# A two-layer hybrid encoder step on one core: another order of the copies and subtractions that feed the gate products

## What was changed

It moves operations in the lists of ScalarE and VectorE and adds or drops none (one list of names, `MIX_ACT`, gives the numbers that the waits count). In the softmax loop the splits of T1, T3, T4 and S2 come one to two units later. At step 0 ScalarE does the copies "a" and "u2" later, "u2" behind the sigmoid table load and gate C11, and VectorE does the normalisation of the last head first. In steps 1 to 11 ScalarE does gate C11 before the copy "u2"; VectorE does `gate_sum` C11 behind `branch_low(i, 0)` and `unit_low(i + 1, "A11")`, and `gate_sum` C12 behind `unit_low(i + 1, "S2")` and `branch_low(i + 1, 1)`. The splits of y2 to y5 stand together. TensorE's and GpSimd's own lists are the same.

```diff
--- before.py
+++ after.py
@@ -84,7 +84,7 @@
 
 NMIX = 12
 MIX_PE = ["A11", "A12", "S2", "S1", "S3", "br1", "A22", "S4", "br0"]
-MIX_ACT = ["a", "u2", "C11", "u3", "C22", "C21", "C12"]
+MIX_ACT = ["a", "C11", "u2", "u3", "C22", "C21", "C12"]
 MIX_DVE = []
 for i in range(NMIX):
     MIX_DVE += ([(i - 1, "m0")] if i else []) + ([(i - 1, "h0")] if i and (i - 1) % 3 else [])
@@ -1968,27 +1968,25 @@
                         if n - 2 - half in MLA_FIRST[1:] and MLA_GROUPS[MLA_FIRST.index(n - 2 - half) - 1] is not None:
                             denominators(MLA_FIRST.index(n - 2 - half) - 1, half)
 
-                    if n in (5, 8, 19, 21, 23, 29):
+                    if n in (5, 8, 19, 22, 25, 31):
                         if n == 5:
                             act.wait_ge(sv_ev[0], at(sv_ev, l, 4))
                         if n == 8:
                             act.wait_ge(outs[0], at(outs, l, 160))
                         if n >= 19:
-                            act.wait_ge(s_mm[0], at(s_mm, l, {19: 18, 21: 18, 23: 22, 29: 30}[n]))
-                        token_high({5: "B11", 8: "B21", 19: "T2", 21: "T1", 23: "T3", 29: "T4"}[n])
-                    if n in (11, 13, 26):
-                        unit_high(0, {11: "A11", 13: "A12", 26: "S2"}[n])
+                            act.wait_ge(s_mm[0], at(s_mm, l, {19: 18, 22: 18, 25: 22, 31: 30}[n]))
+                        token_high({5: "B11", 8: "B21", 19: "T2", 22: "T1", 25: "T3", 31: "T4"}[n])
+                    if n in (11, 13, 28):
+                        unit_high(0, {11: "A11", 13: "A12", 28: "S2"}[n])
                 denominators(HEADS, 0)
-                keep_sum(0, "a")
                 unit_high(0, "S1")
                 denominators(HEADS, 1)
                 unit_high(0, "S3")
-                keep_sum(0, "u2")
+                keep_sum(0, "a")
                 token_high("y0")
                 token_high("y1")
                 branch_high(0, 1)
                 branch_high(0, 0)
-                unit_high(0, "A22")
                 act.preload_act_table_set(TABLE_SIGMOID)
                 def out_high(h, k):
 
@@ -2005,11 +2003,13 @@
                     f(hT_hi[:, k, :], hT[:, k, :], ACT.Copy).then_inc(h_hi[0], 1)
 
                 gate(0, "C11")
+                keep_sum(0, "u2")
+                unit_high(0, "A22")
+                unit_high(0, "S4")
                 keep_sum(0, "u3")
-                unit_high(0, "S4")
                 token_high("B22")
+                unit_high(1, "A11")
                 gate(0, "C22")
-                unit_high(1, "A11")
                 unit_high(1, "A12")
                 unit_high(1, "S1")
                 unit_high(1, "S3")
@@ -2018,26 +2018,17 @@
                 unit_high(1, "S2")
                 unit_high(1, "A22")
                 gate(0, "C12")
+                unit_high(1, "S4")
+                for k in range(2, 6):
+                    token_high(f"y{k}")
                 for i in range(1, NMIX - 1):
                     keep_sum(i, "a")
-                    if i == 1:
-                        unit_high(1, "S4")
-                        token_high("y2")
-                        token_high("y3")
                     branch_high(i, 0)
-                    if i > 1:
-                        unit_high(i + 1, "A11")
-                        unit_high(i + 1, "A12")
+                    unit_high(i + 1, "A11")
+                    unit_high(i + 1, "A12")
+                    gate(i, "C11")
                     keep_sum(i, "u2")
-                    if i == 1:
-                        token_high("y4")
-                        token_high("y5")
-                    gate(i, "C11")
-                    if i == 1:
-                        unit_high(i + 1, "A11")
                     keep_sum(i, "u3")
-                    if i == 1:
-                        unit_high(i + 1, "A12")
                     unit_high(i + 1, "S1")
                     unit_high(i + 1, "S3")
                     gate(i, "C22")
@@ -2045,17 +2036,16 @@
                     branch_high(i + 1, 1)
                     gate(i, "C21")
                     unit_high(i + 1, "A22")
-                    if i == 1:
-                        token_high("y6")
                     gate(i, "C12")
                     unit_high(i + 1, "S4")
                     if i == 1:
+                        token_high("y6")
                         token_high("y7")
                 i = NMIX - 1
                 keep_sum(i, "a")
                 branch_high(i, 0)
+                gate(i, "C11")
                 keep_sum(i, "u2")
-                gate(i, "C11")
                 h_high(0)
                 out_high(0, 0)
                 out_high(0, 1)
@@ -2612,11 +2602,12 @@
                         sample_weights(n + 1)
                     if n - 4 in MLA_FIRST[1:]:
                         normalise(MLA_FIRST.index(n - 4) - 1)
-                    if n in (8, 12, 20, 22, 24, 30):
-                        token_low({8: "B11", 12: "B21", 20: "T2", 22: "T1", 24: "T3", 30: "T4"}[n])
-                    if n in (12, 14, 27):
-                        unit_low(0, {12: "A11", 14: "A12", 27: "S2"}[n])
+                    if n in (8, 12, 20, 23, 26, 32):
+                        token_low({8: "B11", 12: "B21", 20: "T2", 23: "T1", 26: "T3", 32: "T4"}[n])
+                    if n in (12, 14, 29):
+                        unit_low(0, {12: "A11", 14: "A12", 29: "S2"}[n])
                 normalise(HEADS - 1)
+                normalise(HEADS)
 
                 def halves(ap):
                     return ap.rearrange("p (h n) -> p h n", h=2)
@@ -2633,53 +2624,45 @@
 
                 unit_low(0, "S1")
                 unit_low(0, "S3")
-                normalise(HEADS)
+                token_low("y0")
                 gate_sum(0, "C11")
-                token_low("y0")
                 token_low("y1")
                 branch_low(0, 1)
                 branch_low(0, 0)
                 unit_low(0, "A22")
+                unit_low(0, "S4")
                 gate_sum(0, "C22")
-                unit_low(0, "S4")
                 token_low("B22")
                 unit_low(1, "A11")
                 unit_low(1, "A12")
                 merged(0, 1)
-                gate_sum(0, "C12")
                 unit_low(1, "S1")
                 unit_low(1, "S3")
                 branch_low(1, 1)
+                gate_sum(0, "C12")
                 unit_low(1, "S2")
                 unit_low(1, "A22")
+                unit_low(1, "S4")
                 for i in range(1, NMIX - 1):
                     merged(i - 1, 0)
+                    branch_low(i, 0)
+                    unit_low(i + 1, "A11")
+                    gate_sum(i, "C11")
                     if i == 1:
-                        unit_low(1, "S4")
-                        token_low("y2")
-                        token_low("y3")
-                    gate_sum(i, "C11")
-                    branch_low(i, 0)
-                    if i == 1:
-                        token_low("y4")
-                        token_low("y5")
-                    unit_low(i + 1, "A11")
-                    if i > 1:
-                        unit_low(i + 1, "A12")
+                        for k in range(2, 6):
+                            token_low(f"y{k}")
+                    unit_low(i + 1, "A12")
                     gate_sum(i, "C22")
-                    if i == 1:
-                        unit_low(i + 1, "A12")
                     unit_low(i + 1, "S1")
                     unit_low(i + 1, "S3")
                     merged(i, 1)
-                    gate_sum(i, "C12")
                     unit_low(i + 1, "S2")
                     branch_low(i + 1, 1)
+                    gate_sum(i, "C12")
                     unit_low(i + 1, "A22")
+                    unit_low(i + 1, "S4")
                     if i == 1:
                         token_low("y6")
-                    unit_low(i + 1, "S4")
-                    if i == 1:
                         token_low("y7")
                 i = NMIX - 1
                 merged(i - 1, 0)
```

## The computation

```python
def token_mixers(xn, pos, p, hist):
    ...
    u_pool, c_q, c_kv, k_r, q_sb, k_sb, v_sb, gate_pre = split_cols(xn @ p["w_in"], IN_SPLITS)
    ...
    y_mla = sweep_queries(attend_mla, q, pos, k_mla, v_mla, k_pos).reshape(B, L, MLA_HEADS * MLA_V)
    ...
    g = jax.nn.sigmoid(gate_pre).reshape(B, L, N_BRANCH, D_MODEL)
    h = (g[:, :, 0] * (y_pool @ p["w_br_pool"])
         + g[:, :, 1] * (y_mla @ p["w_br_mla"])
         + g[:, :, 2] * (y_sb @ p["w_br_sb"]))
    return h @ p["w_out"], state
```

## Baseline

| | |
|---|---|
| median of 3 runs | 1355.79 us (1354.02 to 1359.26) |
| the profiled execution, its own time | 1354.02 us |
| its span in the trace | 1352.2 us |
| TensorE matmuls busy | 1283.7 us, 95% of the span |
| VectorE busy | 894.5 us, 66% |
| ScalarE busy | 717.0 us, 53% |
| GpSimd busy | 251.7 us, 19% |
| softmax loop of layer 0, 190 to 234 us: TensorE busy | 37.91 of 44.00 us |
| gate steps of layer 0, 250 to 380 us: TensorE busy | all of it |

### One profiled run, no edit

One profiled execution on the slowest core, in us unless ns is written; L12 is line 12 of the kernel. 1 busy time (PEld: TensorE's weight loads), 2 busy tenths in 40 slices (PEclk: granted clock), 3 DMA queues, 4 the chain that ended last, 5 costly groups with the idle time before them and its releaser, 6 DMA issues.

```text
span 1352.2 us, 20026 instructions
## 1 busy us (share of the span) xinstructions
PE 1283.7 (95%) x7566; PEld 1020.7 (75%) x7566; DVE 894.5 (66%) x1352; ACT 717.0 (53%) x1160; POOL 251.7 (19%) x196
## 2 busy tenths in 40 slices
PE   7999998999999999999889999889999999999997
PEld 6785655999998757777577857569999977577764
DVE  5536757876676377887675276668666653878875
ACT  6337856654445345666352387566554534455551
POOL 0310040334330010100333000403433200200102
PEclk9999999999999999999999999999999999999999
DMA  8243030132226369998913200302242162899955
GB/s 275 69 145 100 1 125 1 45 121 87 87 101 234 144 267 398 412 409 291 296 65 95 58 0 0 126 1 87 79 125 87 63 265 113 346 396 412 418 199 214
DMA packets 93304, 228.46 MB, mean 169 GB/s; under 512 B 16459, under 2 KB 60517, under 8 KB 80230
## 3 DMA queue, kind: packets, MB, share of 16 engines
q1 hardware_dynamic: 81126, 179.42, 36.5%
q0 software_dynamic: 7904, 32.64, 6.6%
q10 hardware_dynamic: 4176, 15.09, 2.8%
HBM read 198.57 MB, written 33.79 MB: 172 GB/s over the span
## 4 chain that ended last, share of the span: by engine, by line
PE 42%; DVE 3%; ACT 2%; issue 2%; DMA 1%; PEld 0%; PEldq 0%; ACTq 0%; DVEq 0%; POOLq 0%
PE ps L1568 4%; PE ps L1353 3%; PE ps L1352 3%; PE ps L1354 3%; PE ps L1544 2%; PE ps L1546 2%; PE ps L1545 2%; PE ps L989 2%; PE ps L991 2%; PE ps L990 2%; PE ps L1330 1%; PE ps L1406 1%; PE ps L1408 1%; PE ps L1407 1%; PE ps L1529 1%
## 5 line engine op out<-in xcount | busy, mean ns | idle before, releaser
L888 POOL DMA_INDIRECT rows_back<-xrow_d,row_of x32 | 34.6, 1082 | 423.2 <-PE ps L1529 220.8
L2287 DVE TENSOR_TENSOR wr_r<-wr,work_r 128x512 fp32r<-128x512 f32 (+3 forms) x130 | 95.2, 760 | 25.0 <-ACT work_r L1673 22.2
L1352 PE MATMUL ps<-big_r,work_r 128*128 128x272 f32 x384 | 111.4, 290 | 0.0
L1354 PE MATMUL ps<-big_r,wr_r 128*128 128x272 f32 x384 | 111.1, 289 | 0.0
L1546 PE MATMUL ps<-ew_r,rows_tok_r 128*128 128x512 f32 x256 | 99.9, 390 | 0.0
L2287 DVE TENSOR_TENSOR ew_r<-ew,gu_hi_a_r 128x2048 fp32r<-128x2048 f32 x32 | 73.0, 2286 | 17.0 <-ACT gu_hi_a_r L2093 17.0
L856 POOL TENSOR_TENSOR gate_m<-wr 128x512 f32<-128x512 f32 x24 | 33.4, 1393 | 250.7 <-PE ps L1354 250.3
L990 PE MATMUL ps<-x_ybr_r,work_r 128*128 128x272 f32 x256 | 74.2, 290 | 0.0
L1860 ACT ACTIVATE work<-ps 128x272 f32<-128x272 f32 x72 | 28.5, 396 | 85.0 <-PE ps L1354 84.9
L1352 PEld LDWEIGHTS ps<-big_r,work_r 128*128 128x128 f32 x384 | 73.3, 191 | 0.0
L1354 PEld LDWEIGHTS ps<-big_r,wr_r 128*128 128x128 f32 x384 | 72.9, 190 | 0.0
(11 more groups left out here) (435 smaller groups left out, 3906.3 us busy)
## 6 DMA issues: line engine op xcount, KB each, us to landing
wr<-in_w_in SPq DMA_DIRECT2D x64, 512.0 KB, 4.6
ew<-in_w_exp_gate SPq DMA_DIRECT2D x32, 1024.0 KB, 6.8
ew<-in_w_exp_up SPq DMA_DIRECT2D x32, 1024.0 KB, 10.6
ew<-in_w_exp_down SPq DMA_DIRECT2D x32, 1024.0 KB, 9.8
wr<-in_w_out SPq DMA_DIRECT2D x16, 512.0 KB, 4.9
rows_d<-yo_a ACTq DMA_DIRECT2D x14, 512.0 KB, 8.7
rows_d<-yo_b ACTq DMA_DIRECT2D x14, 512.0 KB, 8.1
rows_d<-in_zeros POOLq DMA_DIRECT2D x10, 512.0 KB, 9.3
```

What stands on the lines that cost most here:

```text
L888: pool.indirect_dma_start(xg[:, e % 2, :], None, xrow_d, bass.IndirectOffsetOnAxis(ap=row_of[:, e:e + 1], axis=0)).then_inc(xg_in[e % 2][0 ...
L1352: mm(bank(b, HALF), hi, x_hi, start=(k == 0 and name in ("A11", "A12", "S1")), stop=False, skip_group_check=True)
L1354: ins = mm(bank(b, HALF), lo, x_hi, start=False, stop=(k == 3), skip_group_check=True)
L2287: return v_.tensor_tensor(o_, a, b, op)
```

## Forecast, written ahead of the run

TensorE was taken to bound the kernel where the change acts, so only its waits count. Terms of 2 x (4.2 - 0.5 + 0.3) = 8 us lost, taken as 6 us, gave 1362 us, range 1352 to 1369.

## Measured

The edit cost 1.2% of the run time.

The changed kernel takes 1374.12 us (median of 4 runs, 1371.17 to 1377.46) against 1357.04 us before on the same chip: slower by 17.1 us, ratio 1.0125 (95% interval 1.0104 to 1.0144). The forecast was 1362 us with a range up to 1369. It had the direction and not the size. The profiled launch has a span of 1373.1 us.

A forecast was written before the change was run, and what follows sets the result against it.

The forecast's parts named there:

- TensorE bounds the gate steps, and the change counts only through its waits: Gate steps 1 to 11: TensorE never waits before the change, so only waits that appear or go alter the time.
- "u2" behind gate C11 makes S3 wait about 1.1 us in steps 3, 6 and 9: Steps 3, 6, 9: late gate sum delays gate C11, then copy "u2", so TensorE waits about 1.1 us before S3.
- Step 1 waits about 0.9 us: Step 1, where four token splits now stand ahead: the same pattern should make TensorE wait about 0.9 us.
- Step 0 gains 0.5 us a layer: Step 0: branch subtraction comes earlier but "u2" waits behind the table load, moving the wait ahead of S3; 0.5 us gained.
- The softmax loop loses 0.3 us a layer: Softmax loop: T4's split no longer precedes the awaited exponential, but T3's and S2's precede others; about 0.3 us lost, net.
- The sum was cut from 8 to 6 us because waits partly absorb one another: Whole kernel, both layers: terms sum to 8 us lost, taken as 6 us since waits partly absorb one another.
- The way to a faster kernel, slack on VectorE and the waits of 1.49 and 2.69 us gone: Gate steps stay without waits; 1.49 and most of 2.69 us go: about 1348 us; faster by over 0.5% had chance 0.1.

## Afterwards

### Why the prediction was wrong: the waits of product S2 were not counted

The main cause of the 17.1 us: on VectorE the gate sum C12 was put behind the low parts that follow it, and on ScalarE the copy "u2" behind gate C11. Both engines do their lists in order, so PSUM copies that TensorE needs came late. The late C12 makes product S2 wait for the copy "a": 3.05 us in step 1, where four token splits had also been put ahead of "a", and 0.35 us in most of the steps 3, 6 and 9. The late "u2" makes product S3 wait 0.4 to 0.64 us. With the order of both put back and the rest of the change kept (the sum C11 late, the splits ahead of "a", the new softmax loop and step 0), the kernel took 1357.05 us, ratio 1.0008 (0.9993 to 1.0023) to the kernel before. The forecast was 1362 us, with a chance of 0.41 for slower by over 0.5%, which is what came.

**TensorE bounds the gate steps, and the change counts only through its waits: right.** Matmuls waited nowhere in steps 1 to 11 before; in the changed kernel products S2 and S3 wait, and each step is longer by its waits and 0.2 us or so for each restart: in step 6 of layer 0 waits of 0.35 and 0.60 us go with 15.00 us instead of 13.56. What this step leaves out is the clock (last section), which made one of the waits dearer by 1.5 us.

**"u2" behind gate C11 makes S3 wait about 1.1 us in steps 3, 6 and 9: the mechanism right, one of two waits missed.** These steps lost 1.4 us each in layer 1, and 0.6, 1.4 and 1.4 us in layer 0, where step 2 lost 0.8 besides. The chain of gate sum, gate and "u2" came as worked out: where both waits stand, S3 starts 7.39 us after A11 instead of 6.03, so 1.36 us late where 1.1 was forecast. But the wait ahead of S3 is only 0.60 to 0.64 us of that, as an earlier one of 0.35, ahead of S2, has moved TensorE already. With "u2" ahead of the gate again in the changed kernel the S3 waits of steps 2 to 9 went and 1370.11 us were measured; the waits of 0.35 us ahead of S2 stayed. They come from gate C12, which makes S4's copy and the copy "a" behind it late: moving the sum C12 alone in the kernel before made just those, 0.6 us for each of steps 3, 6 and 9, and 1362.50 us. The prediction had counted the late C12 only as 0.4 us on the way to "u2".

**Step 1 waits about 0.9 us: wrong, and this is the step that failed.** It lost 3.2 us in layer 0 and 4.8 in layer 1. The prediction's pattern was the copy "u2" and product S3; it passed over the copy "a", which stands ahead of "u2" in ScalarE's list and which S2 needs, two products before S3. In the changed kernel gate C12 of step 0 ran at 256.89 us, where it had run at 253.56; S4's copy and four token splits (2.28 us) followed, then "a" at 259.93, and S2 waited 3.05 us. By the runs and rows two moves had to meet for this. With the splits ahead of "a" alone, the kernel took 1356.19 us and step 1 lost nothing, as the splits filled 2.1 us of ScalarE's idle time. With the sum C12 late alone, step 1 lost nothing either: gate C12 was as late (256.34 us), but "a" came right behind it, at 256.86. No run took only the splits back out of the changed kernel; their part is read from these rows. With C12 of step 0 put back in the changed kernel, the wait was 0.62 us. Of the 8 us that step 1 loses in both layers, 2.4 us stay then; TensorE now reaches step 1 earlier, as step 0 is 1.4 us shorter, and the splits have used up ScalarE's spare time.

The Trainium skill, page "SBUF — State Buffer", section "SBUF: two separate sides", says that GpSimd and a VectorE operation with two SBUF inputs take turns at a shared pair of ports and that the second one blocks fully. The trace agrees: the first subtraction ahead of the late sum takes 1.82 us beside a GpSimd sum of 1.30 us, and 0.68 us in the kernel before, where it began as the GpSimd sum ended. So the sum was put behind a subtraction that was held up. The changed kernel, then the kernel before:

```profile
253.45 1.30 POOL L856 TENSOR_TENSOR wr<-wr 128x512 f32<-128x512 f32 x1
253.47 1.82 DVE L2277 TENSOR_TENSOR gate_m_r<-gate_m,work_r 128x512 fp32r<-128x512 f32 x1
```

```profile
252.16 1.30 POOL L856 TENSOR_TENSOR wr<-wr 128x512 f32<-128x512 f32 x1
253.44 0.68 DVE L2287 TENSOR_TENSOR gate_m_r<-gate_m,work_r 128x512 fp32r<-128x512 f32 x1
```

**Step 0 gains 0.5 us a layer: the direction right, too small.** It gained 1.4 us: 20.26 us before, 18.84 after. The waits of TensorE there fell only from 2.69 us in one piece to 2.3 in three. The prediction had the wait move ahead of S3, where 0.51 us stand; the largest, 1.61 us, stands ahead of S2 and is for the copy "a" again. The rest of the gain is the clock (last section).

**The softmax loop loses 0.3 us a layer: about right,** 0.5 us measured in each. The later split of T4 shortened the wait of 1.49 us to 0.49, the split of T3 lengthened one of 0.22 us to 1.22, and that of S2 made one of 0.39.

**The sum was cut from 8 to 6 us because waits partly absorb one another: wrong in size.** It does happen: when the wait of step 1 fell from 3.05 to 0.62 us, step 2 grew by 0.6 and 1.3 us. But it was applied to a sum in which each term had been taken alone and the largest was missing. For both layers together, the loop was forecast to lose 0.6 us and lost 1.0; step 0 was to gain 1.0 and gained 2.8; step 1 was to lose 1.8 and lost 8.0; steps 3, 6 and 9 were to lose 6.6, and steps 2 to 10 lost 8.8. The measured terms make 15 us against 17.1 in the time, whose interval begins at 14.1; what the other 2 us are stays open. Most of the 7 us between the two sums is the term of step 1.

**The way to a faster kernel, slack on VectorE and the waits of 1.49 and 2.69 us gone: it did not come.** The loop and step 0 as changed, all else as before, took 1355.44 us, ratio 0.9987 (0.9971 to 1.0003). In both places other waits came for those that went.

### What to carry to other kernels

When operations are moved in the list of an engine that works in order, go through everything behind each of them, up to the next idle time of that engine, and set each one's end against the moment at which the bounding engine wants it; the first consumer counts, not the one that the move was about. An engine with idle time can absorb one delay for nothing, as ScalarE did with the splits alone and with the late sum alone in step 1, and not two in the same place, so moves that are each free have to be priced together. A copy that frees a PSUM bank for the bounding engine should not stand behind an operation that waits for a third engine; here that order cost 4 us (1374.12 against 1370.11).

### What the hardware showed that was not expected

A wait of TensorE can cost more than itself, by the clock behind it. Windows of the kernel before (layer 0, behind the wait of 2.69 us), and then of the changed kernel behind the wait of 3 us in layers 0 and 1 (columns: length; busy time of PE, PEld, DVE, ACT, POOL; granted clock; DMA share; GB/s):

```profile
246.80:252.00 5.20, 5.20 (x29) 5.20 (x30) 4.13 (x7) 3.95 (x8) 1.53 (x1) 0.67 0.00 2
```

```profile
260.40:266.00 5.60, 5.60 (x45) 5.60 (x46) 5.14 (x7) 2.97 (x7) 2.01 (x2) 1.00 0.00 0
937.60:943.20 5.60, 5.56 (x32) 5.59 (x33) 4.78 (x8) 2.33 (x5) 0.52 (x1) 0.70 0.01 3
```

Behind 2.69 us of idle time the granted clock was 0.67 for 5.2 us, so part of the stretch ran at 1.2 instead of 2.4 GHz, with matmuls 0.23 us apart instead of 0.125. Behind a wait of 3.05 us it stayed at 1.00 in layer 0, and behind one of 3.04 us in layer 1 it was 0.70, with 32 matmuls in the time of 45: that is why the same wait cost 3.2 us in one layer and 4.8 in the other. In the kernel with "u2" ahead of the gate the clock was 0.70 behind this wait in both layers, and step 1 took 21.36 and 21.39 us; so the cheaper wait of layer 0 was luck. With the idle time of step 0 split in waits of 1.61, 0.51 and 0.22 us the clock of this stretch was 1.00, which is most of what step 0 gained:

```profile
241.00:249.00 8.00, 6.10 (x47) 5.95 (x48) 6.95 (x10) 6.95 (x14) 2.94 (x2) 1.00 0.02 4
```

The Trainium skill, page "TensorE: Matmul & The Clock Gate", "Part 1: The HAM clock gate", tells of two rates of the clock, the lower one after the engine has been idle, and calls the number of matmuls that run at the lower one, at a kernel's start, run-variable. The rows agree on the two rates. In the middle of a kernel they show a variation too: two waits of one length and place, in two layers, had different clocks behind them.
